# Routing of a mixture-of-experts block: TensorE's rank and placing matmuls behind later projections, other tiles scaled on GpSimd, the first half's totals summed ahead

## The chip, the cores and the metric

The kernel runs on one Trainium2 chip, on all 8 of its cores, each with one sequence of the batch of 8. The cores exchange nothing. The metric is the device time of the slowest core in microseconds (us). A core has TensorE (PE, matmuls and transposes), VectorE (DVE), ScalarE (ACT), GpSimd (POOL) and SyncE (SP, which only issues transfers). Each engine runs its own list of instructions in order, and the lists meet at semaphores.

## The reference, cut to what matters

The part before routing (projections, sparse attention, pooling, gates) is not touched. What follows chooses for each row one of 4 groups and in it the best 2 of 8 experts:

```python
    h = h + merged @ w_out[l]
    h = h + _hier_moe(_rmsnorm(h, norm2_g[l]), w_group_router[l], b_group_router[l],
...
def _hier_moe(u, w_gr, b_gr, w_er, b_er, w_gate, w_up, w_down):
...
    g_sel = jnp.argmax(g_logits, axis=-1)                                   # top-1 group
...
    e_sel = jnp.take_along_axis(e_logits, g_sel[:, None, None], axis=1)[:, 0]  # (N,E)
    top_v, top_i = lax.top_k(e_sel, TOP_E)
    p_e = jax.nn.softmax(top_v, axis=-1)
...
        hg = jax.nn.silu(jnp.einsum('nd,edf->nef', uf, w_gate[g])) * jnp.einsum('nd,edf->nef', uf, w_up[g])
        y = y + jnp.einsum('nef,efd->nd', hg * gate[:, g, :, None], w_down[g])
```

## The kernel before, in words

The core's 2048 rows are 16 tiles of 128 rows. The kernel gives each expert up to 192 rows (`CAP`), so routing has to find for every row which two experts it goes to, at which rank among that expert's rows, and has to turn this into lists of row numbers by which an indirect transfer gathers rows from `urow_d` in HBM.

The stage `route` walks the tiles in the order `WALK` (below, tile t is the one at place t of that order, 0 to 15). For each tile, spread over several turns of a loop over t that stands in each engine's program:

- TensorE projects it with `w_out` (16 matmuls of 512 columns, two halves, into one of three banks: the join, L1665). VectorE adds each half to `h` (L1568). The join of half i waits until half i-3 is added (`s_add` at i-2), since they share a bank.
- ScalarE squares and sums the tile (L1430) and takes the root (L1432). VectorE inverts it (L1552).
- The normalised row `xn2` is made in one of two ways: for even tiles by one instruction of VectorE (L1559), for odd tiles by a scaling on ScalarE into the single buffer `t32` (L1424) and a multiply with the gains on GpSimd (L1416). `x2_ready` waits for the one or the other.
- ScalarE sends `xn2` to HBM (L1438). TensorE transposes it (8 transposes, L1673), ScalarE copies the result (L1441), TensorE multiplies it by the router's weights (8 matmuls of 36 columns, L1681), and VectorE adds the bias: the tile's logits (L1572). `xn2` of tile u is transposed in turn u+2, its logits are made in turn u+3.

The router's decisions are made for half the tiles at a time. For the first half (tiles 0 to 7) VectorE's 30 small steps (`dve_route_half`: L1467 products and comparisons, L1470 reductions) are spread over the turns 11 to 14, nine places in each. After step 21 the table `hot` (row x expert, 0 or 1) is ready. TensorE then counts ranks (`pe_ranks`: one matmul with the triangle `tri_bf`, L1628, and seven with `ones_m`, L1635), which steps 26 to 29 read. Then VectorE builds a selection matrix for each tile and choice (`pick_rows`, L1541, 16 of them per half), and TensorE places the row numbers with two matmuls of 64 columns for each (`pe_place`, L1645 and L1646). `rsel` has 8 buffers, so a selection also waits for the placing 8 before it.

In TensorE's list the ranks of the first half stand at the end of turn 13, behind the router's matmuls and ahead of the join of tile 14. The first five placings stand at the end of turn 14, ahead of the join of tile 15, the next nine at the end of turn 15, the last two at the end of turn 16.

The second half (tiles 8 to 15) begins when the logits of tile 15 are there: the 30 steps, the ranks, now with eight further matmuls (L1631, 256 columns each) that add the counts of the first half's eight tiles, 16 selections, 16 placings. `routing_end` follows: three steps on VectorE for the overflow flag (`ovf`: is any rank 192 or more), the wait for the last placing, and 12 steps that turn the placings into the lists `idx_g` (step 10, L1613) and `idx_s`. GpSimd's gathers (`pull`, L1712) wait for `idx_g`, then TensorE's first transposes of gathered rows (`pe_turn`, L1763) open the stage `experts`: 32 experts, with gate, up and down matmuls (L1787, L1804), their weights streamed from HBM into four buffers by SyncE, which loads the next into a buffer once its user is done. The first three experts' weights are loaded during `route`, the fourth after the flag (step 15).

Of the kernel before, what the change touches and what calls it, by code (L numbers as in the profile page):

```python
# [19 lines left out]
NT = 16  # L20
# [309 lines left out]
def build(cap=CAP):  # L330
# [37 lines left out]
    with ExitStack() as es:  # L368
# [1000 lines left out]

        def x2_ready(w, t):  # L1370
            if t % 2 == 0:
                w.wait_ge(s_xdve, t // 2 + 1)
            else:
                w.wait_ge(s_xpool, t // 2 + 1)
# [30 lines left out]
        def pool_route(pool, w):  # L1405
            gates_ended(w)
            w.wait_ge(d_rc, 64)
            pool.tensor_copy(out=tri_bf, in_=rconst[:, 0:128]).then_inc(s_rset, 1)
            pool.memset(ones_m, 1.0).then_inc(s_rset, 1)
            pool.tensor_copy(out=iota_bf, in_=rconst[:, 128:384]).then_inc(s_rset, 1)  # L1410
            for t in range(1, NT, 2):
                w.wait_ge(s_t32, t // 2 + 1)
                if t >= 6:
                    w.wait_ge(d_ur[t % 6], 16 * (t // 6))
                    w.wait_ge(s_flip2, t - 5)
                pool.tensor_tensor(out=xn2[t % 6], in0=t32, in1=gbc[1], op=ALU.mult).then_inc(s_xpool, 1)  # L1416

        def act_route(act, w):
            gates_ended(w)
            for t in range(NT + 2):  # L1420
                if 1 <= t < NT + 1 and (t - 1) % 2 == 1:
                    w.wait_ge(s_hrs, t)
                    w.wait_ge(s_xpool, (t - 1) // 2)
                    act.activation(out=t32, in_=hacc[:, WALK[t - 1], :], func=AF.Identity,  # L1424
                                   scale=rstd2[:, WALK[t - 1]:WALK[t - 1] + 1]).then_inc(s_t32, 1)
# [118 lines left out]
        def dve_route(dve, w):  # L1544
            gates_ended(w)
            left = []
            for t in range(NT + 4):
                if 1 <= t < NT + 1:
# [4 lines left out]
                    if u % 2 == 0:  # L1553
                        w.wait_ge(d_rc, 64)
                        w.wait_ge(s_hrs, u + 1)
                        if u >= 6:
                            w.wait_ge(d_ur[u % 6], 16 * (u // 6))
                            w.wait_ge(s_flip2, u - 5)
                        dve.scalar_tensor_tensor(out=xn2[u % 6], in0=hacc[:, j, :], scalar=rstd2[:, j:j + 1], in1=gbc[1],  # L1559
                                                 op0=ALU.mult, op1=ALU.mult).then_inc(s_xdve, 1)  # L1560
# [29 lines left out]
        def routing_end(dve, w):  # L1590
# [8 lines left out]
            step(0, dve.tensor_tensor(out=mx1, in0=rank1, in1=rank2, op=ALU.max))  # L1599
            step(1, dve.tensor_reduce(out=rmax[:, 0:1], in_=mx1, axis=AX.X, op=ALU.max))  # L1600
            step(2, dve.tensor_scalar(out=ovf[:, 0:1], in0=rmax[:, 0:1], scalar1=float(cap), scalar2=None, op0=ALU.is_ge))
            w.wait_ge(s_place, 2 * NT)
            step(3, dve.tensor_copy(out=cc[:, :, 0:32], in_=la))
            step(4, dve.tensor_copy(out=cc[0:64, :, 32:48], in_=lc[0:64, :, :, 0]))
            step(5, dve.tensor_copy(out=cc[64:128, :, 32:48], in_=lc[64:128, :, :, 1]))
            step(6, dve.tensor_scalar(out=cw[:, 0, :], in0=cc[:, 0, :], scalar1=0.5, scalar2=FAR, op0=ALU.is_lt, op1=ALU.mult))
            step(7, dve.scalar_tensor_tensor(out=cw[:, 1, :], in0=cc[:, 1, :], scalar=128.0, in1=cc[:, 0, :], op0=ALU.mult,
                                             op1=ALU.add))
            step(8, dve.scalar_tensor_tensor(out=cw[:, 2, :], in0=cw[:, 1, :], scalar=-1.0, in1=cw[:, 0, :], op0=ALU.add,
                                             op1=ALU.add))  # L1610
            step(9, dve.tensor_scalar(out=cw[:, 1, :], in0=cc[:, 1, :], scalar1=15.5, scalar2=-2048.0, op0=ALU.is_ge,
                                      op1=ALU.mult))
            step(10, dve.tensor_tensor(out=idx_g, in0=cw[:, 1, :], in1=cw[:, 2, :], op=ALU.add))  # L1613
# [8 lines left out]
        def pe_ranks(pe, w, g):  # L1622
# [5 lines left out]
            pe.matmul(rkb, lhsT=tri_bf, rhs=hot[:, j0:j0 + NH].rearrange("p a b -> p (a b)"), start=True, stop=False)  # L1628
            if g == 1:
                for j in range(NH, NT):  # L1630
                    pe.matmul(rkb, lhsT=ones_m, rhs=mk_ap(hot, 32 * j, [[pstep(hot), 128], [0, NH], [1, 32]]),  # L1631
                              start=False, stop=False)
# [4 lines left out]
            last.then_inc(s_rank, 1)  # L1637

# [9 lines left out]

        def pe_first_routing(pe, w, n0, n1):
            for n in range(n0, n1):  # L1650
                if n == 22:
                    pe_ranks(pe, w, 0)
                elif 31 <= n < 31 + NT:
                    pe_place(pe, w, 0, n - 31)

        def pe_route(pe, w):
            gates_ended(w)
            for t in range(NT + 4):
                if t < NT:
                    j = WALK[t]  # L1660
                    for hh in range(2):
# [5 lines left out]
                        last.then_inc(s_join, 1)  # L1667
                if 2 <= t < NT + 2:
# [15 lines left out]
                if t >= NH + 3:  # L1684
                    pe_first_routing(pe, w, 9 * (t - NH - 3), 9 * (t - NH - 2))
            pe_first_routing(pe, w, 9 * (NT + 4 - NH - 3), 100)
# [3 lines left out]
            w.wait_ge(rv_t.sem, rv_t.at[('end', 2)])  # L1690
# [40 lines left out]
        def pool_experts(pool, w, x0, x1):  # L1731
            if x0 == 0:
                w.wait_ge(rv_t.sem, rv_t.at[('end', 10)])
# [40 lines left out]
        def pe_gate_up(pe, w, x_, i):  # L1774
# [4 lines left out]
            if x_ < 2:  # L1779
                w.wait_ge(s_add, 2 * NT)  # L1780
                w.wait_ge(s_ut2, NT)
                w.wait_ge(rv_t.sem, rv_t.at[('end', 15 if x_ else 5)])
# [9 lines left out]
        def pe_down(pe, w, y_, sub):  # L1792
# [4 lines left out]
            w.wait_ge(rv_t.sem, rv_t.at[('end', 5)])  # L1797
# [507 lines left out]
```

## Time and profile before

| | us |
|---|---|
| before, median of 3 runs | 1279.49 |
| lowest and highest of the 3 | 1267.2 and 1285.61 |
| the profiled execution's own time | 1270.48 |
| its span, slowest core (core 3) | 1268.9 |
| spans of the other cores | 1248.2 to 1265.6 |

The page of the profile, of core 3: busy time of the engines, then the span in 40 slices of 31.7 us each.

```profile
PE 968.9 (76%) x7254; PEld 562.0 (44%) x7254; DVE 758.7 (60%) x1255; ACT 669.8 (53%) x1022; POOL 507.2 (40%) x925
...
PE   1888778888999889797799999896466978788000
...
DVE  2647388999898989876323433357522333233695
...
PEclk9989898999999999898989999998668898888555
DMA  9603487566556566589999450262249999996895
```

A digit is the busy share of a slice in tenths; PEclk is TensorE's granted clock in tenths of full speed. The stage `route` runs from about 808 to 932 us, the slices 26 to 29 (counted from 1); the experts follow until about 1173.

### The profile page before, as it was taken

Reading aid. Unit: us, or ns where it says so; the run is one execution under the profiler, and the core shown is the slowest. Engines: PE = TensorE matmul, PEld = TensorE weight load, DVE = VectorE, ACT = ScalarE, POOL = GpSimd, SP = SyncE. Lnnn points to the kernel's source line nnn. Section 1 sums busy time; section 2 is a strip of 40 time slices with the busy share of each in tenths; the row PEclk is TensorE's granted clock in tenths of the full one; section 3 lists DMA queues with packets and bytes.
Section 4 is the critical chain, followed back from the end, with each engine's and each line's share of the span. In section 5 each row is a group of like instructions: output and inputs, shape, how many; then the busy total and the mean of one; then the engine's idle time right before and its main releaser. Section 6 shows DMA issues by size and latency. Waiting matters only on the chain.

```text
span 1268.9 us, 22953 instructions; the slowest of 8 cores (1248.2 to 1268.9 us)
## 1 busy us (share of the span) xinstructions
PE 968.9 (76%) x7254; PEld 562.0 (44%) x7254; DVE 758.7 (60%) x1255; ACT 669.8 (53%) x1022; POOL 507.2 (40%) x925
## 2 busy tenths in 40 slices
PE   1888778888999889797799999896466978788000
PEld 1554433443545455565544444343355756565000
DVE  2647388999898989876323433357522333233695
ACT  4944777887878988585622222365122533333342
POOL 1128676555566766577511100022034343342122
PEclk9989898999999999898989999998668898888555
DMA  9603487566556566589999450262249999996895
GB/s 195 161 2 40 51 97 100 93 97 101 84 84 93 93 99 92 79 119 120 128 169 114 63 73 1 92 230 111 75 154 322 291 313 306 313 312 234 263 328 219
DMA packets 72141, 187.53 MB, mean 148 GB/s; under 512 B 16696, under 2 KB 28472, under 8 KB 65872
## 3 DMA queue, kind: packets, MB, share of 16 engines
q0 software_dynamic: 49136, 87.35, 41.9%
q1 hardware_dynamic: 18272, 86.05, 21.8%
q10 hardware_dynamic: 4608, 12.58, 2.5%
q8 instruction: 63, 1.03, 0.3%
q14 instruction: 62, 0.51, 0.1%
HBM read 222.93 MB, written 88.08 MB: 245 GB/s over the span
## 4 chain that ended last, share of the span: by engine, by line
PE 49%; DMA 14%; issue 11%; ACT 10%; DVE 8%; POOL 6%; ACTq 0%; POOLq 0%; SPq 0%; DVEq 0%
PE ps L1313 9%; DMA R<-u_rows,R 8%; DMA R<-y_rows 4%; PE ps L1099 4%; PE ps L1787 4%; PE ps L1080 4%; PE ps L1082 4%; ACT R L1130 3%; PE ps L1804 3%; PE ps L1041 3%; PE ps L1665 3%; PE ps L1302 2%; PE ps L1307 2%; PE ps L821 2%; PE ps L1026 2%
## 5 line engine op out<-in xcount | busy, mean ns | idle before, releaser
L1236 DVE TENSOR_SCALAR_CACHE_REDUCE R<-R 128x656 bf16<-128x656 f32 (+14 forms) x240 | 335.5, 1425 | 51.1 <-POOL R L989 47.8
L1169 ACT ACTIVATE R<-ps,R 128x1024 bf16<-128x1024 f32 x152 | 168.1, 1115 | 53.3 <-PE ps L1082 43.1
L1130 ACT ACTIVATE R<-ps 128x800 bf16<-128x800 f32 (+14 forms) x176 | 142.8, 846 | 26.8 <-PE ps L1026 18.7
L1901 DVE COPY R<-ps 128x512 f32<-128x512 f32 x64 | 44.2, 690 | 128.4 <-PE ps L1804 127.5
L1080 PE MATMUL ps<-R 128*128 128x512 bf16 x304 | 117.8, 387 | 2.8 <-ACT R L1169 2.3
L1082 PE MATMUL ps<-R 128*128 128x512 bf16 x304 | 117.6, 387 | 0.0
L985 POOL TENSOR_SCALAR R<-R 128x1 f32<-128x1 f32 x240 | 78.1, 325 | 98.6 <-DVE R L1236 95.5
L1313 PE MATMUL ps<-R 128*128 128x512 bf16 x512 | 116.9, 382 | 0.0
L1787 PE MATMUL ps<-R 128*128 128x192 bf16 x1024 | 105.0, 261 | 8.4 <-issue 7.6
L1787 PEld LDWEIGHTS ps<-R 128*128 128x128 bf16 x1024 | 91.9, 104 | 31.5 <-issue 24.5
L1332 DVE TENSOR_TENSOR R<-R,ps 128x512 f32<-128x512 f32 x64 | 44.0, 688 | 103.5 <-ACT R L1322 71.2
L1041 PE MATMUL ps<-R 128*128 128x400 bf16 (+14 forms) x352 | 90.6, 348 | 19.6 <-ACT R L1130 17.5
L989 POOL TENSOR_SCALAR R<-R 128x1 f32<-128x1 f32 x225 | 86.1, 383 | 39.1 <-POOL R L985 38.0
L1099 PE MATMUL ps<-R 128*128 128x129 bf16 x1216 | 94.5, 223 | 8.0 <-ACT R L1169 6.4
L1099 PEld LDWEIGHTS ps<-R 128*128 128x128 bf16 x1216 | 76.7, 99 | 34.1 <-issue 28.2
L1313 PEld LDWEIGHTS ps<-R 128*128 128x128 bf16 x512 | 50.5, 99 | 61.6 <-issue 2.1
L1720 POOL DMA_INDIRECT y_rows<-R x32 | 31.9, 996 | 108.6 <-DVE R L1901 73.3
L1804 PE MATMUL ps<-R 128*128 128x512 bf16 (+1 forms) x256 | 72.4, 407 | 1.7 <-ACT R L1866 1.6
L1763 PE MATMUL ps<-R 128*128 128x128 bf16 x384 | 36.8, 255 | 45.4 <-DMA R<-u_rows,R 44.1
L1866 ACT COPY R<-ps 128x512 f32<-128x512 f32 x64 | 37.4, 584 | 62.8 <-PE ps L1804 61.1
L1026 PE MATMUL ps<-R 32*128 32x400 bf16 (+14 forms) x352 | 60.3, 349 | 12.5 <-ACT R L1130 6.9
L1843 ACT COPY R<-ps 128x1024 bf16<-128x1024 bf16 x32 | 31.7, 1014 | 65.3 <-PE ps L1763 65.2
(205 smaller groups left out, 1761.7 us busy)
## 6 DMA issues: line engine op xcount, KB each, us to landing
R<-expert_bf SPq DMA_DIRECT2D x32, 1024.0 KB, 10.8
R<-x SPq DMA_DIRECT2D x32, 512.0 KB, 6.0
expert_bf<-w_eg POOLq DMA_DIRECT2D x32, 512.0 KB, 6.2
expert_bf<-w_eu POOLq DMA_DIRECT2D x32, 512.0 KB, 6.4
expert_bf<-w_ed POOLq DMA_DIRECT2D x32, 512.0 KB, 6.4
R<-expert_bf SPq DMA_DIRECT2D x32, 512.0 KB, 11.9
R<-y_rows SPq DMA_DIRECT2D x16, 1024.0 KB, 29.6
out<-R ACTq DMA_DIRECT2D x16, 512.0 KB, 12.1
```

The source lines that it names most:

```text
L989: pool.tensor_scalar(out=mids[:, n:n + 1], in0=dds[:, n - 1:n], scalar1=Wc[:, n:n + 1], scalar2=mids[:, n - 1:n], op0=ALU.subtract, op1=AL ...
L1026: last = pe.matmul(wide[:, 512 * i:512 * i + c1 - c0], lhsT=iqT_all[32 * a_:32 * a_ + 32, g_, 128 * j:128 * (j + 1)], rhs=ikT[32 * a_:32 * ...
L1041: last = pe.matmul(banks[PSS][:, 0:c1 - c0], lhsT=diag2[p % 2][:, h, :], rhs=rbuf[ITEM_AT[(p, k)] % 2][:, i, 0:c1 - c0], start=(h == 0), s ...
L1080: pe.matmul(o, lhsT=cnT[:, kc0:kc0 + 128], rhs=qabs2[p % 2][:, 4 * q:4 * q + 4, :], start=True, stop=False)
L1082: last = pe.matmul(o, lhsT=mask, rhs=mk_ap(ident_bf, 0, [[pstep(ident_bf), 128], [0, 4], [1, 128]]), start=False, stop=True)
L1099: done = pe.matmul(acc[:, c0:c0 + 129], lhsT=pT[g // 2 % 2][:, h0:h0 + 128], rhs=ckeys[:, KEYS[p][ci], 0:129], start=False, stop=last and ...
L1130: act.activation(out=rbuf[at % 2][:, :, 0:c1 - c0], in_=v3(pairs[plan.place[('index', p, k)]][:, 0:1024], 512)[:, :, 0:c1 - c0], func=AF.R ...
L1169: act.activation(out=pT[n % 2], in_=pairs[plan.place[('logit', n)]][:, 0:1024], func=AF.Exp, scale=ATTN_SCALE, bias=negsh[:, p % 2:p % 2 + ...
L1236: dve.tensor_scalar(out=junk2[p % 2][:, 0:S], in0=score3[p % 3][:, 0:S], scalar1=mids[:, n - 1:n], scalar2=None, op0=ALU.is_ge, op1=ALU.ad ...
L1313: last = pe.matmul(banks[set_ + 2 + i][:, 0:512], lhsT=wt[:, kc, n4 * 128:(n4 + 1) * 128], rhs=uT[:, kc, c0:c0 + 512], start=(kc == 0), st ...
L1787: last = pe.matmul(banks[2 + 2 * (x_ % 2) + i][:, CAP * fh:CAP * (fh + 1)], lhsT=wbuf[x_ % 4][:, c_:c_ + 128], rhs=xTm[x_ % 4][:, kc, :], ...
L1804: last = pe.matmul(banks[6 + hh][lo:hi, 0:512], lhsT=hd[:, f, t0:t1_], rhs=wt[:, c_:c_ + 512], start=(f == 0), stop=(f == 1))
```

## The change

Five edits, all within the stage `route` and its end:

1. Tiles 12 and 14 get their `xn2` by ScalarE and GpSimd instead of VectorE; tile 15 gets it by VectorE instead (`X2_DVE`, `X2_POOL`). GpSimd's multiplies are then for 1, 3, 5, 7, 9, 11, 12, 13, 14: nine instead of eight, four of them for tiles in a row.
2. TensorE's ranks of the first half stand behind the join of tile 14 and ahead of the transposes of tile 12.
3. Its first five placings stand behind the join of tile 15, ahead of the transposes of tile 13. The other placings stay.
4. The eight matmuls with the first half's totals stand behind the last placing of the first half, ahead of the transposes of tile 15, and start the sum that the second half's ranks go on with.
5. In `routing_end` the three overflow steps stand behind `idx_g`, so that they are the steps 8 to 10; `idx_g` is step 7. The waits on these step numbers follow.

```diff
             return mk_ap(ap, 0, [[pr, 128], [1, NT], [0, n]])
+        X2_DVE = [0, 2, 4, 6, 8, 10, NT - 1]
+        X2_POOL = [t for t in range(NT) if t not in X2_DVE]
+
         def x2_ready(w, t):
-            if t % 2 == 0:
-                w.wait_ge(s_xdve, t // 2 + 1)
+            if t in X2_DVE:
+                w.wait_ge(s_xdve, X2_DVE.index(t) + 1)
             else:
-                w.wait_ge(s_xpool, t // 2 + 1)
+                w.wait_ge(s_xpool, X2_POOL.index(t) + 1)
         def load_gu_w(sp, x_):
...
             pool.tensor_copy(out=iota_bf, in_=rconst[:, 128:384]).then_inc(s_rset, 1)
-            for t in range(1, NT, 2):
-                w.wait_ge(s_t32, t // 2 + 1)
+            for i, t in enumerate(X2_POOL):
+                w.wait_ge(s_t32, i + 1)
                 if t >= 6:
...
             for t in range(NT + 2):
-                if 1 <= t < NT + 1 and (t - 1) % 2 == 1:
+                if t - 1 in X2_POOL:
                     w.wait_ge(s_hrs, t)
-                    w.wait_ge(s_xpool, (t - 1) // 2)
+                    w.wait_ge(s_xpool, X2_POOL.index(t - 1))
                     act.activation(out=t32, in_=hacc[:, WALK[t - 1], :], func=AF.Identity,
...
                     dve.reciprocal(out=rstd2[:, j:j + 1], in_=rstd2[:, j:j + 1]).then_inc(s_hrs, 1)
-                    if u % 2 == 0:
+                    if u in X2_DVE:
                         w.wait_ge(d_rc, 64)
...
             w.wait_ge(rv_t.sem, rv_t.at[(1, ROUTE_PER_HALF - 1)])
-            step(0, dve.tensor_tensor(out=mx1, in0=rank1, in1=rank2, op=ALU.max))
-            step(1, dve.tensor_reduce(out=rmax[:, 0:1], in_=mx1, axis=AX.X, op=ALU.max))
-            step(2, dve.tensor_scalar(out=ovf[:, 0:1], in0=rmax[:, 0:1], scalar1=float(cap), scalar2=None, op0=ALU.is_ge))
             w.wait_ge(s_place, 2 * NT)
-            step(3, dve.tensor_copy(out=cc[:, :, 0:32], in_=la))
-            step(4, dve.tensor_copy(out=cc[0:64, :, 32:48], in_=lc[0:64, :, :, 0]))
-            step(5, dve.tensor_copy(out=cc[64:128, :, 32:48], in_=lc[64:128, :, :, 1]))
-            step(6, dve.tensor_scalar(out=cw[:, 0, :], in0=cc[:, 0, :], scalar1=0.5, scalar2=FAR, op0=ALU.is_lt, op1=ALU.mult))
-            step(7, dve.scalar_tensor_tensor(out=cw[:, 1, :], in0=cc[:, 1, :], scalar=128.0, in1=cc[:, 0, :], op0=ALU.mult,
+            step(0, dve.tensor_copy(out=cc[:, :, 0:32], in_=la))
+            step(1, dve.tensor_copy(out=cc[0:64, :, 32:48], in_=lc[0:64, :, :, 0]))
+            step(2, dve.tensor_copy(out=cc[64:128, :, 32:48], in_=lc[64:128, :, :, 1]))
+            step(3, dve.tensor_scalar(out=cw[:, 0, :], in0=cc[:, 0, :], scalar1=0.5, scalar2=FAR, op0=ALU.is_lt, op1=ALU.mult))
+            step(4, dve.scalar_tensor_tensor(out=cw[:, 1, :], in0=cc[:, 1, :], scalar=128.0, in1=cc[:, 0, :], op0=ALU.mult,
                                              op1=ALU.add))
-            step(8, dve.scalar_tensor_tensor(out=cw[:, 2, :], in0=cw[:, 1, :], scalar=-1.0, in1=cw[:, 0, :], op0=ALU.add,
+            step(5, dve.scalar_tensor_tensor(out=cw[:, 2, :], in0=cw[:, 1, :], scalar=-1.0, in1=cw[:, 0, :], op0=ALU.add,
                                              op1=ALU.add))
-            step(9, dve.tensor_scalar(out=cw[:, 1, :], in0=cc[:, 1, :], scalar1=15.5, scalar2=-2048.0, op0=ALU.is_ge,
+            step(6, dve.tensor_scalar(out=cw[:, 1, :], in0=cc[:, 1, :], scalar1=15.5, scalar2=-2048.0, op0=ALU.is_ge,
                                       op1=ALU.mult))
-            step(10, dve.tensor_tensor(out=idx_g, in0=cw[:, 1, :], in1=cw[:, 2, :], op=ALU.add))
+            step(7, dve.tensor_tensor(out=idx_g, in0=cw[:, 1, :], in1=cw[:, 2, :], op=ALU.add))
+            step(8, dve.tensor_tensor(out=mx1, in0=rank1, in1=rank2, op=ALU.max))
+            step(9, dve.tensor_reduce(out=rmax[:, 0:1], in_=mx1, axis=AX.X, op=ALU.max))
+            step(10, dve.tensor_scalar(out=ovf[:, 0:1], in0=rmax[:, 0:1], scalar1=float(cap), scalar2=None, op0=ALU.is_ge))
             step(11, dve.tensor_tensor(out=cw[:, 2, :], in0=cw[:, 1, :], in1=cw[:, 2, :], op=ALU.add))
...
             w.wait_ge(rv_t.sem, rv_t.at[(g, 21)])
-            pe.matmul(rkb, lhsT=tri_bf, rhs=hot[:, j0:j0 + NH].rearrange("p a b -> p (a b)"), start=True, stop=False)
-            if g == 1:
-                for j in range(NH, NT):
-                    pe.matmul(rkb, lhsT=ones_m, rhs=mk_ap(hot, 32 * j, [[pstep(hot), 128], [0, NH], [1, 32]]),
-                              start=False, stop=False)
+            pe.matmul(rkb, lhsT=tri_bf, rhs=hot[:, j0:j0 + NH].rearrange("p a b -> p (a b)"), start=(g == 0), stop=False)
             for j in range(j0, j0 + NH - 1):
...
             last.then_inc(s_rank, 1)
+
+        def pe_first_totals(pe, w):
+
+            for j in range(NH, NT):
+                pe.matmul(banks[RKB][:, 0:256], lhsT=ones_m, rhs=mk_ap(hot, 32 * j, [[pstep(hot), 128], [0, NH], [1, 32]]),
+                          start=(j == NH), stop=False)
         def pe_place(pe, w, g, n):
...
                       stop=sp_).then_inc(s_place, 1)
-
-        def pe_first_routing(pe, w, n0, n1):
-            for n in range(n0, n1):
-                if n == 22:
-                    pe_ranks(pe, w, 0)
-                elif 31 <= n < 31 + NT:
-                    pe_place(pe, w, 0, n - 31)
         def pe_route(pe, w):
...
                         last.then_inc(s_join, 1)
+                if t == NH + 6:
+                    pe_ranks(pe, w, 0)
+                elif t == NH + 7:
+                    for n in range(5):
+                        pe_place(pe, w, 0, n)
                 if 2 <= t < NT + 2:
...
                     last.then_inc(s_rlog, 1)
-                if t >= NH + 3:
-                    pe_first_routing(pe, w, 9 * (t - NH - 3), 9 * (t - NH - 2))
-            pe_first_routing(pe, w, 9 * (NT + 4 - NH - 3), 100)
+                if t == NH + 7:
+                    for n in range(5, 14):
+                        pe_place(pe, w, 0, n)
+                elif t == NH + 8:
+                    for n in range(14, NT):
+                        pe_place(pe, w, 0, n)
+                    pe_first_totals(pe, w)
             pe_ranks(pe, w, 1)
...
                 pe_place(pe, w, 1, n)
-            w.wait_ge(rv_t.sem, rv_t.at[('end', 2)])
+            w.wait_ge(rv_t.sem, rv_t.at[('end', 10)])
             w.wait_ge(s_lg, NT)
...
             if x0 == 0:
-                w.wait_ge(rv_t.sem, rv_t.at[('end', 10)])
+                w.wait_ge(rv_t.sem, rv_t.at[('end', 7)])
                 w.wait_ge(s_flip2, NT)
...
                 w.wait_ge(s_ut2, NT)
-                w.wait_ge(rv_t.sem, rv_t.at[('end', 15 if x_ else 5)])
+                w.wait_ge(rv_t.sem, rv_t.at[('end', 15 if x_ else 2)])
             w.wait_ge(s_hid if i else s_sil, x_ - 1)
...
             w.wait_ge(d_wdn[y_ % 4], 16 * (y_ // 4 + 1))
-            w.wait_ge(rv_t.sem, rv_t.at[('end', 5)])
+            w.wait_ge(rv_t.sem, rv_t.at[('end', 2)])
             lo, hi = (0, 128) if sub == 0 else (p0, p0 + 64)
```

TensorE's list, at the turns 13 and 14: the join is the x16 row, the ranks the rows of falling width, the transposes x8 of 128 columns, the router x8 of 36. Before:

```order
L1665 MATMUL ps<-R 128x512 x16
L1673 MATMUL ps<-R 128x128 x8
L1681 MATMUL ps<-R 128x36 x8
L1628 MATMUL ps<-R 128x256
L1635 MATMUL ps<-R 128x224
...
L1635 MATMUL ps<-R 128x32
L1665 MATMUL ps<-R 128x512 x16
```

In the changed kernel:

```order
L1663 MATMUL ps<-R 128x512 x16
L1676 MATMUL ps<-R 128x128 x8
L1684 MATMUL ps<-R 128x36 x8
L1663 MATMUL ps<-R 128x512 x16
L1631 MATMUL ps<-R 128x256
L1634 MATMUL ps<-R 128x224
...
L1634 MATMUL ps<-R 128x32
L1676 MATMUL ps<-R 128x128 x8
```

The second join of the piece, that of tile 14, now stands ahead of the ranks.

VectorE's list, turn 13: reciprocal, scaling of tile 12, the two adds of tile 13, logits, then the routing steps 18 to 25. Before:

```order
L1552 RECIPROCAL R<-R 128x1
L1559 SCALAR_TENSOR_TENSOR R<-R 128x1024
L1568 TENSOR_TENSOR R<-ps,R 128x512 x2
L1572 TENSOR_TENSOR R<-ps,R 128x36
L1467 TENSOR_TENSOR R<-R 128x64
L1467 TENSOR_TENSOR R<-R 128x256 x3
L1467 TENSOR_TENSOR R<-R 128x8x32 x4
```

In the changed kernel:

```order
L1555 RECIPROCAL R<-R 128x1
L1571 TENSOR_TENSOR R<-ps,R 128x512 x2
L1575 TENSOR_TENSOR R<-ps,R 128x36
L1470 TENSOR_TENSOR R<-R 128x64
L1470 TENSOR_TENSOR R<-R 128x256 x3
L1470 TENSOR_TENSOR R<-R 128x8x32 x4
```

The scaling is gone from this place; all else stands as it did.

TensorE's list once more, from the transposes of tile 14 on, before:

```order
L1673 MATMUL ps<-R 128x128 x8
L1681 MATMUL ps<-R 128x36 x8
L1645 MATMUL ps<-R 128x64
L1646 MATMUL ps<-R 128x64
...
L1673 MATMUL ps<-R 128x128 x8
L1681 MATMUL ps<-R 128x36 x16
L1628 MATMUL ps<-R 128x256
L1631 MATMUL ps<-R 128x256 x8
L1635 MATMUL ps<-R 128x224
```

In the changed kernel:

```order
L1676 MATMUL ps<-R 128x128 x8
L1684 MATMUL ps<-R 128x36 x8
L1650 MATMUL ps<-R 128x64
L1651 MATMUL ps<-R 128x64
...
L1641 MATMUL ps<-R 128x256 x8
L1676 MATMUL ps<-R 128x128 x8
L1684 MATMUL ps<-R 128x36 x16
L1631 MATMUL ps<-R 128x256
L1634 MATMUL ps<-R 128x224
```

The totals (256 columns x8) moved from the second half's ranks to ahead of the transposes of tile 15.

## Rows read from the trace of the kernel before

**Rows 1.** core 3, engines in two stretches: PE, PEld, DVE, ACT, POOL busy (instructions), clock, DMA.

```profile
867.00:878.50 11.50, 5.09 (x49) 2.90 (x49) 9.90 (x25) 5.17 (x9) 2.35 (x1) 0.82 0.06 24
932.60:1186.00 253.40, 195.32 (x1664) 147.20 (x1664) 76.92 (x138) 86.81 (x134) 91.66 (x91) 0.86 0.89 284
```

**Rows 2.** timeline of TensorE: start, duration, [idle before <- releaser].

```profile
867.56 3.61 PE L1665 MATMUL ps<-R 128*128 128x512 bf16 x16
...
872.29 0.36 PE L1681 MATMUL ps<-R 128*128 128x36 bf16 x8
878.46 0.37 PE L1628 MATMUL ps<-R 128*128 128x256 bf16 x1 [5.81 <-DVE R L1467]
...
887.34 0.19 PE L1645 MATMUL ps<-R 128*128 128x64 bf16 x1 [2.81 <-DVE R L1541]
...
888.25 5.11 PE L1665 MATMUL ps<-R 128*128 128x512 bf16 x16
...
900.95 0.21 PE L1645 MATMUL ps<-R 128*128 128x64 bf16 x1 [2.86 <-DVE R L1541]
...
901.37 1.05 PE L1673 MATMUL ps<-R 128*128 128x128 bf16 x8
...
913.04 1.91 PE L1631 MATMUL ps<-R 128*128 128x256 bf16 x8
...
921.38 0.24 PE L1646 MATMUL ps<-R 128*128 128x64 bf16 x1
```

**Rows 3.** timeline of VectorE, the same columns.

```profile
867.44 1.29 DVE L1568 TENSOR_TENSOR R<-ps,R 128x512 f32<-128x512 f32 x2
...
868.75 2.65 DVE L1467 TENSOR_TENSOR R<-R 128x64 f32<-128x64 f32 x2
...
874.01 1.28 DVE L1559 SCALAR_TENSOR_TENSOR R<-R 128x1024 bf16<-128x1024 f32 x1 [0.24 <-DVE R L1552]
...
876.51 3.92 DVE L1467 TENSOR_TENSOR R<-R 128x64 f32<-128x64 f32 x8
...
882.22 0.69 DVE L1568 TENSOR_TENSOR R<-ps,R 128x512 f32<-128x512 f32 x1 [1.71 <-PE ps L1665]
...
894.27 1.84 DVE L1541 TENSOR_SCALAR R<-R 128x256 bf16<-128x256 bf16 x9
...
898.66 2.34 DVE L1541 TENSOR_SCALAR R<-R 128x256 bf16<-128x256 bf16 x2 [0.27 <-issue]
...
904.34 0.20 DVE L1572 TENSOR_TENSOR R<-ps,R 128x36 f32<-128x36 f32 x1 [1.37 <-PE ps L1681]
...
915.81 0.42 DVE L1467 TENSOR_TENSOR R<-R,ps 128x256 f32<-128x256 f32 x1 [0.96 <-PE ps L1635]
...
921.99 0.23 DVE L1603 COPY R<-ps 128x64 f32<-128x64 f32 x1 [0.17 <-DVE R L1601]
```

**Rows 4.** timeline of GpSimd.

```profile
868.96 2.35 POOL L1416 TENSOR_TENSOR R<-R 128x1024 bf16<-128x1024 f32 x1 [7.45 <-ACT R L1424]
882.02 2.38 POOL L1416 TENSOR_TENSOR R<-R 128x1024 bf16<-128x1024 f32 x1 [10.70 <-ACT R L1424]
898.38 2.34 POOL L1416 TENSOR_TENSOR R<-R 128x1024 bf16<-128x1024 f32 x1 [13.98 <-ACT R L1424]
925.69 1.14 POOL L1712 DMA_INDIRECT R<-u_rows,R  x1 [24.97 <-DVE R L1616]
```

**Rows 5.** timeline of ScalarE: the scaling ahead of GpSimd's last pass.

```profile
896.96 1.16 ACT L1424 ACTIVATE R<-R 128x1024 f32<-128x1024 f32 x1
```

**Rows 6.** core 0, first and last start of the experts' transposes and down matmuls.

```profile
L1763 PE MATMUL ps<-R x384: 219/226/314, 927.3 to 1138.4; 128*128 128x128 bf16 x192
...
L1804 PE MATMUL ps<-R x226: 376/379/634, 939.8 to 1156.1; 128*64 128x512 bf16 x64, 128*128 128x512 bf16 x49
```

**Rows 7.** core 3, the same.

```profile
L1763 PE MATMUL ps<-R x384: 216/227/314, 932.6 to 1155.0; 128*128 128x128 bf16 x192
...
L1804 PE MATMUL ps<-R x256: 376/379/634, 945.2 to 1172.7; 128*128 128x512 bf16 x64, 128*64 128x512 bf16 x64
```

## The prediction

> **What bounds the kernel now.** I read the page's slices first: in slices 26 to 29 both TensorE's and the transfers' digits fall, and nothing else is at 9. So this stretch is bound by no engine's throughput but by who waits for whom. The windows then split it. From 867 to 878.5 VectorE is busy for 9.90 of 11.5 us and TensorE for 5.09 [rows 1]; the experts' stage behind it moves 284 GB/s with the DMA at 0.89 and is another matter. The timelines of the four engines then give the chain. TensorE stands three times for VectorE: 5.81 us ahead of the first half's ranks, 2.81 ahead of the first five placings, 2.86 ahead of the last two [rows 2]. Behind the first two stands a join that has no need of what it waits for. The same pattern is on all eight cores' timelines.
>
> Two more things are to be seen. First, TensorE's clock drops after such a stand: tile 13's join took 3.61 us, tile 15's, right behind the 2.81 us, 5.11 [rows 2]. Second, GpSimd's pass over a tile, 2.35 us [rows 4], stops VectorE. Two products of 64 columns took 2.65 us at 868.75 [rows 3], and ended at 871.40, just after the pass of 868.96 to 871.31 [rows 4]; eight such steps, seven of them wider, took 3.92 [rows 3], so two should take about 0.6. The selections at 898.66 took 2.34 for two [rows 3], under the pass of 898.38, where nine took 1.84 at 894.27 [rows 3]. The add at 882.22, which reads PSUM, took its plain 0.69 under the pass of 882.02 [rows 3, 4].
>
> The Trainium skill ("SBUF — State Buffer", section "Who interferes with whom") has this as a rule: a VectorE instruction with two SBUF inputs, or a tensor_scalar in a two-port mode, and a GpSimd instruction that reads SBUF lock each other out, whichever starts second waits for all of the other, and a reduction never does. The trace agrees: held at 868.75 (2.65) and at 898.66 (2.34), not held at 882.22 (0.69). The rule speaks against giving GpSimd more tiles where VectorE is the late one; of reductions under a pass no run here shows anything yet, and with the rule the sum below stays 6.1, where with reductions held it would be 4.2.
>
> **The change, replayed from 872.65 us**, where tile 10's router matmuls end (872.29 + 0.36) [rows 2] and TensorE has the ranks next.
>
> *Step 1, `hot`.* Without tile 12's scaling (1.28 at 874.01, after a 0.24 gap) [rows 3] the adds of tile 13 start right behind the reciprocal that ended at 873.77, as they do in the turn before (867.44) [rows 3]; steps 18 to 25 start at about 875.05 instead of 876.51. But the scaling goes to ScalarE at 873.9, and GpSimd starts 1.42 us behind ScalarE's start (896.96 to 898.38) [rows 4, 5]: its pass lies at 875.3 to 877.6 and stops step 19. Steps 19 to 21 at 0.49 each (3.92/8) [rows 3] then end at 879.1. Before, the ranks started at 878.46 [rows 2]. So `hot` comes 0.6 later: what VectorE sheds (1.5) is more than taken back by the hold (2.1).
>
> *Step 2, the join of tile 14 ahead of the ranks.* It runs in the time that was idle: half one from 872.65, half two behind tile 13's first add (874.4), done at 876.3. It is hidden entirely; without the 5.81 us it would cost its 3.6. The ranks start at 879.1. They have 1152 columns against the totals' 2048, which took 1.91 [rows 2], so about 1.1. With tile 12's transposes and tile 11's router (0.9) TensorE reaches the join of tile 15 at about 881.1 instead of 888.25 [rows 2]. I give it 5.1 again, as TensorE has stood for 2.8: done at 886.2 instead of 893.4.
>
> *Step 3, turn 14 on VectorE.* Step 25 ends at 881.1, the adds of tile 14 need no wait (1.3), steps 26 to 29 run to 884.7, the five selections to 885.7. GpSimd's pass for tile 13 lies at 882.8 to 885.1. The products of steps 26 and 28 read PSUM, as the add that was not held; for the two reductions there is no row. If they are held, it costs up to 1.9; nearest is the add, also with one SBUF input, so I take 0, and 0.4 for the selections: 886.1. The placings now stand behind the join and wait for nothing (2.81 saved).
>
> *Step 4, turn 15.* Tile 14's pass on GpSimd lies at 887.8 to 890.1. Selections 5 to 13 are due at 888.3 and are held: they end at 891.9 (0.1 and 1.84 behind the pass), placings at 892.2. Queued behind them on TensorE are tile 14's transposes and tile 13's router, to 893.1. VectorE meanwhile scales tile 15 itself (892.3 to 893.6), then logits and the last two selections, 894.2. With no pass of GpSimd here the third wait of 2.86 is gone. Placings end at 894.6.
>
> *Step 5, the totals.* Eight matmuls of 256 columns now stand ahead of tile 15's transposes, and here nothing hides them: I take 1.8 (1.91 is what they took behind a long stand of TensorE; with the clock at 2.4 instead of 1.2 GHz half of it, the bound below). Tile 15's transposes start at 896.4 instead of 901.37, and its logits 2.97 later (904.34 - 901.37) [rows 2, 3], at 899.35. **5.0 us sooner.**
>
> *Step 6, the second half.* The totals' 1.9 are gone from its ranks, but VectorE waits only 0.96 for them [rows 3], of which 0.1 is the usual gap: **0.85**. The overflow steps move behind `idx_g`. The copy that reads the placings started at 921.99 [rows 3]; the last placing (921.38 + 0.24) [rows 2] ended at 921.62, so it can start at about 921.75: **0.25**. The flag comes some 0.8 later against `idx_g`; the fourth expert's weights wait for it, and VectorE's steps 11 to 14, TensorE's one matmul and the 7 us from GpSimd's first gather at 925.69 [rows 4] to the first transposes at 932.6 [rows 7] cover that; uncovered it would cost 0.8.
>
> Sum: 5.0 + 0.85 + 0.25 = **6.1 us**, at the first gathers. The experts' loads are each started by an earlier expert's end, so I carry the shift through to the end: 1270.48 - 6.1 = 1264.4 for an execution like the profiled one. That one is 9 below the median of the three runs; the four executions shown have the median 1275.0, and from it I get 1268.9. I say 1269.
>
> **Bounds of the sum.** Most: if no pass meets VectorE's work, 2.1 in step 1, 0.4 in step 3 and some 1.8 in step 4 come back, and the totals at full clock give 0.9: a gain of 11. Least: reductions held (1.9) and the join of tile 15 slower still (3.61 at full clock is 7.2 at half, 2.1 more; the passes cover part): a gain of 2.5.
>
> **The rivals.** (a) *The passes and the totals eat it.* Four passes in a row on GpSimd, each stopping VectorE for 2.1, against three waits of TensorE removed. For it: VectorE is busy for 9.90 of 11.5 and is the late one. Against: the joins no longer queue behind it. Gain 0 to 3: 1272 to 1275. The change not doing what it says is this case too: if join 14's second half were held by the adds past 879, ranks and placings would shift with it.
>
> (b) *No collisions, full clock.* Gain 8 to 11: 1264 to 1267. For it: the moments of step 3 and 4 are uncertain by a microsecond. Against: step 1's collision starts from rows.
>
> (c) *Slower: the experts' stage takes it back with interest.* From first transposes to last down matmul, core 3 needs 240.1 us (932.6 to 1172.7) [rows 7] and core 0 228.8 (927.3 to 1156.1) [rows 6] for like work. With the DMA at 0.89 it is transfers that meet or miss each other which make this. The spread is 11.3; if the new start makes the slowest core's stage longer by more than 6.1, the kernel is slower, by up to 5: 1275 to 1280. For it: the cores that start early do not end early in proportion. Against: all cores shift alike.
>
> **How the numbers follow.** The forecast (gain 4 to 8) gets 0.60, (a) 0.12, (b) 0.10, (c) 0.13, and 0.05 is for what I don't see. The executions shown spread over 18.4 us, half of it on either side of 1269 is 1260 to 1278; the cases' ends widen it to 1257 to 1281. All cases lie within 2% (25 us, about what a measurement of this kernel can tell from no change): 0.96 for that, 0.02 on each side for a case that none of these rows shows.
>
> **What would show it.** Step 1: VectorE's products of turn 13 take about 6 us for eight instead of 3.92, the ranks start 0.6 later against the tile's reciprocal. Step 2: tile 14's join lies ahead of the ranks, and the idle time ahead of the ranks is near 2.8, not 5.81. Steps 3 and 4: no wait ahead of the first placings, one of about 2.5 ahead of the sixth. Step 5: from the end of tile 10's router matmuls to the logits of tile 15, 26.7 instead of 31.7. Step 6: no VectorE wait for the ranks. The prediction is wrong if reductions are stopped too, if a different pass comes to lie on the chain, or if the experts' stage of the slowest core changes by more than the shift.

## The result and the profile after

| | before | changed |
|---|---|---|
| median of 20 runs, us | 1276.61 | 1263.39 |
| lowest of 20 | 1267.2 | 1257.86 |
| the profiled execution's own time | 1270.48 | 1259.23 |
| span of its slowest core | 1268.9 (core 3) | 1257.7 (core 0) |

The ratio of the changed kernel to the one before is 0.9921, 95% interval 0.9893 to 0.9949: 10.1 us faster, between 6.5 and 13.7. The medians in the table also hold the executions in which the cores of a die ran at a lower clock (up to 1367.81), which the ratio leaves out. A second measurement of the same kernel, among the experiments, gave 0.9932 (0.9901 to 0.9962). The forecast was 6.1 us.

TensorE's timeline of the changed kernel, core 0 (start, duration, [idle before <- releaser]), answers to [rows 2]:

```profile
870.28 3.61 PE L1663 MATMUL ps<-R 128*128 128x512 bf16 x16
...
875.01 0.36 PE L1684 MATMUL ps<-R 128*128 128x36 bf16 x8
875.22 1.89 PE L1663 MATMUL ps<-R 128*128 128x512 bf16 x8
877.31 1.89 PE L1663 MATMUL ps<-R 128*128 128x512 bf16 x8 [0.20 <-DVE R L1571]
881.88 0.27 PE L1631 MATMUL ps<-R 128*128 128x256 bf16 x1 [2.69 <-DVE R L1470]
...
883.12 3.61 PE L1663 MATMUL ps<-R 128*128 128x512 bf16 x16
888.07 0.19 PE L1650 MATMUL ps<-R 128*128 128x64 bf16 x1 [1.34 <-DVE R L1544]
...
890.62 0.21 PE L1650 MATMUL ps<-R 128*128 128x64 bf16 x1 [0.64 <-DVE R L1544]
...
892.92 0.21 PE L1650 MATMUL ps<-R 128*128 128x64 bf16 x1 [2.03 <-DVE R L1544]
...
896.74 1.90 PE L1641 MATMUL ps<-R 128*128 128x256 bf16 x8
898.42 1.06 PE L1676 MATMUL ps<-R 128*128 128x128 bf16 x8
```

The join of tile 14, in two halves, now fills what was the wait of 5.81 us ahead of the ranks; 2.69 of it are left. Tile 15's join is 3.61 long, not 5.11. The totals (L1641) stand right ahead of the last transposes and take 1.90.

VectorE's timeline, core 0, answers to [rows 3]:

```profile
877.78 6.07 DVE L1470 TENSOR_TENSOR R<-R 128x64 f32<-128x64 f32 x8
...
885.13 0.41 DVE L1470 TENSOR_TENSOR R<-R,ps 128x256 f32<-128x256 f32 x1
885.64 0.42 DVE L1473 TENSOR_REDUCE R<-R 128x8 f32<-128x256 f32 x1
886.16 0.42 DVE L1470 TENSOR_TENSOR R<-R,ps 128x256 f32<-128x256 f32 x1
886.69 0.42 DVE L1473 TENSOR_REDUCE R<-R 128x8 f32<-128x256 f32 x1
...
890.20 3.95 DVE L1544 TENSOR_SCALAR R<-R 128x256 bf16<-128x256 bf16 x9
...
901.40 0.20 DVE L1575 TENSOR_TENSOR R<-ps,R 128x36 f32<-128x36 f32 x1 [1.02 <-PE ps L1684]
...
912.09 0.42 DVE L1470 TENSOR_TENSOR R<-R,ps 128x256 f32<-128x256 f32 x1 [0.17 <-DVE R L1470]
...
918.00 0.22 DVE L1603 COPY R<-ps 128x64 f32<-128x64 f32 x1 [0.52 <-PE ps L1651]
```

And GpSimd's, which answers to [rows 4]: the passes over the tiles 12, 13 and 14, and the first gather.

```profile
878.05 2.35 POOL L1419 TENSOR_TENSOR R<-R 128x1024 bf16<-128x1024 f32 x1 [4.01 <-ACT R L1427]
885.49 2.35 POOL L1419 TENSOR_TENSOR R<-R 128x1024 bf16<-128x1024 f32 x1 [5.09 <-ACT R L1427]
890.35 2.35 POOL L1419 TENSOR_TENSOR R<-R 128x1024 bf16<-128x1024 f32 x1 [2.51 <-ACT R L1427]
921.70 1.14 POOL L1719 DMA_INDIRECT R<-u_rows,R  x1 [29.00 <-DVE R L1617]
```

The pass of 878.05 makes the eight products of turn 13 last 6.07 instead of 3.92, the pass of 890.35 makes nine selections last 3.95 instead of 1.84. The pass of 885.49, which ends at 887.84, lies over a reduction, the second product that reads PSUM and a second reduction, and all three keep their 0.42. (The first such product was ending as the pass began.)

**Milestones.** The stage's start differs between cores and executions (803 to 817 us), but distances from it do not: on all eight cores of a profile they agree to 0.3 us up to the first gather. So I read, for each core, the first or last start of a line (logits L1572 or L1575, and so on) less the first start of the join, and take the median of the eight cores. Behind the first gather the cores differ by 2 to 3 us, so the last row is rougher:

| us from the first join | before | changed | gain |
|---|---|---|---|
| first half's ranks | 69.8 | 70.5 | -0.7 |
| logits of tile 15 | 95.8 | 90.0 | 5.8 |
| second half's ranks | 104.3 | 98.6 | 5.7 |
| copy of the placings | 113.5 | 106.6 | 6.9 |
| first gather | 117.1 | 110.3 | 6.8 |
| experts' first gate-up matmul | 128.5 | 122.2 | 6.3 |

The rows of one core from which such a number comes, here core 3 before (last start of the logits 904.3, first start of the join 808.7):

```profile
L1572 DVE TENSOR_TENSOR R<-ps,R x16: 177/196/196, 828.4 to 904.3; 128x36 f32<-128x36 f32 x16
```

```profile
L1665 PE MATMUL ps<-R x256: 376/379/634, 808.7 to 893.0; 128*128 128x512 bf16 x128
```

### The profile page after: what moved, and what is told of

It reads as the page before. It is cut to its first block, busy times and chain, and to the rows that moved or that the text cites. A ratio compares the mean times of both kernels' runs of the same rounds, so it can differ in the third digit from the quotient of the medians.

```text
span 1257.7 us, 22954 instructions; the slowest of 8 cores (1244.2 to 1257.7 us)
## 1 busy us (share of the span) xinstructions
PE 964.7 (77%) x7254; PEld 556.4 (44%) x7254; DVE 759.4 (60%) x1254; ACT 672.3 (53%) x1023; POOL 512.6 (41%) x926
## 3 DMA queue, kind: packets, MB, share of 16 engines
q8 instruction: 63, 1.03, 0.3%
## 4 chain that ended last, share of the span: by engine, by line
PE 51%; DMA 12%; ACT 12%; issue 11%; DVE 7%; POOL 5%; ACTq 0%; SPq 0%; POOLq 0%; DVEq 0%; another core or an unknown queue 0%
PE ps L1313 9%; DMA R<-u_rows,R 6%; PE ps L1099 5%; DMA R<-y_rows 4%; PE ps L1794 4%; ACT R L1130 4%; PE ps L1080 4%; PE ps L1041 4%; PE ps L1082 4%; PE ps L1811 3%; PE ps L1026 2%; PE ps L1302 2%; PE ps L1307 2%; PE ps L1050 2%; ACT R L1169 2%
## 5 line engine op out<-in xcount | busy, mean ns | idle before, releaser
L1082 PE MATMUL ps<-R 128*128 128x512 bf16 x304 | 115.8, 381 | 0.0
L1041 PE MATMUL ps<-R 128*128 128x400 bf16 (+14 forms) x352 | 93.7, 359 | 19.2 <-ACT R L1130 17.0
L1794 PE MATMUL ps<-R 128*128 128x192 bf16 x1024 | 100.6, 254 | 6.8 <-issue 6.1
L1794 PEld LDWEIGHTS ps<-R 128*128 128x128 bf16 x1024 | 88.2, 101 | 29.2 <-issue 22.1
L1099 PEld LDWEIGHTS ps<-R 128*128 128x128 bf16 x1216 | 77.5, 99 | 34.2 <-issue 27.8
L1313 PEld LDWEIGHTS ps<-R 128*128 128x128 bf16 x512 | 50.4, 99 | 61.5 <-issue 1.9
L1719 POOL DMA_INDIRECT R<-u_rows,R x48 | 49.5, 1031 | 47.2 <-DVE R L1617 29.0
L1322 ACT ACTIVATE R<-ps 128x512 f32<-128x512 f32 x32 | 19.1, 597 | 88.8 <-PE ps L1313 88.8
```

The costliest lines, as they stand in the source:

```text
L1041: last = pe.matmul(banks[PSS][:, 0:c1 - c0], lhsT=diag2[p % 2][:, h, :], rhs=rbuf[ITEM_AT[(p, k)] % 2][:, i, 0:c1 - c0], start=(h == 0), s ...
L1082: last = pe.matmul(o, lhsT=mask, rhs=mk_ap(ident_bf, 0, [[pstep(ident_bf), 128], [0, 4], [1, 128]]), start=False, stop=True)
L1099: done = pe.matmul(acc[:, c0:c0 + 129], lhsT=pT[g // 2 % 2][:, h0:h0 + 128], rhs=ckeys[:, KEYS[p][ci], 0:129], start=False, stop=last and ...
L1313: last = pe.matmul(banks[set_ + 2 + i][:, 0:512], lhsT=wt[:, kc, n4 * 128:(n4 + 1) * 128], rhs=uT[:, kc, c0:c0 + 512], start=(kc == 0), st ...
L1794: last = pe.matmul(banks[2 + 2 * (x_ % 2) + i][:, CAP * fh:CAP * (fh + 1)], lhsT=wbuf[x_ % 4][:, c_:c_ + 128], rhs=xTm[x_ % 4][:, kc, :], ...
```

## The experiments

Two questions: which edit gives the 5.8 and which takes, and does a shift of the routing's end arrive in full at the end of the kernel? Theory A of the first: the order of TensorE's list gives the gain, and GpSimd's additional passes cost VectorE more than they spare it. Its rival: the moved scalings are needed. The first question is decided by the milestones, which the profile of a repeat gave again to 0.1 us; the total decides the second. Runs 2, 3, 4 and 10 have no ratio of the totals.

**1. TensorE's order alone.** The kernel before with only this, totals left in `pe_ranks`:

```diff
+                if t == NH + 6:
+                    pe_ranks(pe, w, 0)
+                elif t == NH + 7:
+                    for n in range(5):
+                        pe_place(pe, w, 0, n)
                 if 2 <= t < NT + 2:
...
-                if t >= NH + 3:
-                    pe_first_routing(pe, w, 9 * (t - NH - 3), 9 * (t - NH - 2))
-            pe_first_routing(pe, w, 9 * (NT + 4 - NH - 3), 100)
+                if t == NH + 7:
+                    for n in range(5, 14):
+                        pe_place(pe, w, 0, n)
+                elif t == NH + 8:
+                    for n in range(14, NT):
+                        pe_place(pe, w, 0, n)
```

> The kernel before with only TensorE's order changed: the first half's ranks behind the join of tile 14, its first five placings behind the join of tile 15. Scaling of tiles, totals and the flag's steps as before. Measured from the stage's first join to the logits of tile 15 (before 95.8 us, changed kernel 90.0 on the median core). Theory A (the gain is the order, and the moved scalings cost VectorE more by GpSimd's holds than they shed): 89.5, as good as the whole change or better, ranks at 69.8 as before; the last pass of GpSimd (tile 15) still holds two selections. Theory B (the moved scalings are needed for the gain): 92 to 94. Total against before: A 0.993 to 0.996, B 0.997 to 0.999.

Measured: ranks 69.8, logits of tile 15 89.6, copy 107.2, first gather 110.9; total 0.995 (0.9908 to 0.9992). Theory A. The order alone brings the logits 6.2 us sooner, more than the whole change (5.8). The total does not tell A from B, since its interval holds both; the milestone does. Which of the two moves, the ranks or the placings, gives how much of the 6.2 was not separated. VectorE's timeline, core 3, shows what is left of GpSimd's last pass: two selections at 1.93.

```profile
889.52 1.84 DVE L1541 TENSOR_SCALAR R<-R 128x256 bf16<-128x256 bf16 x9
...
894.40 1.93 DVE L1541 TENSOR_SCALAR R<-R 128x256 bf16<-128x256 bf16 x2 [0.27 <-issue]
```

**2. The scalings alone.** The kernel before with this and the indices that follow from it:

```diff
+        X2_DVE = [0, 2, 4, 6, 8, 10, NT - 1]
+        X2_POOL = [t for t in range(NT) if t not in X2_DVE]
```

> The kernel before with only the scalings moved (12 and 14 to GpSimd, 15 to VectorE). Theory A: ranks at 70.5 instead of 69.8 from the first join (hold of 2.1 against 1.5 shed), logits of tile 15 about 1.3 earlier than before (94.5), from the last tile alone. Theory B: ranks at 69 or sooner, logits 3 or more earlier.

Measured: ranks 70.5, logits 95.6, copy 113.3. The 0.7 at the ranks is theory A's; the gain at the logits is 0.2, less than the 1.3 that I gave it. TensorE's timeline of core 7 shows why: the wait ahead of the ranks is longer (6.52 us), so tile 14's join, still behind them, starts later and takes 5.72 us, where the kernel before has 4.42. Tile 15's takes 5.30 (before 5.11).

```profile
880.37 0.37 PE L1631 MATMUL ps<-R 128*128 128x256 bf16 x1 [6.52 <-DVE R L1470]
...
881.33 5.72 PE L1668 MATMUL ps<-R 128*128 128x512 bf16 x16
...
891.46 5.30 PE L1668 MATMUL ps<-R 128*128 128x512 bf16 x16
```

Tile 14's join in the kernel before, core 3:

```profile
879.42 4.42 PE L1665 MATMUL ps<-R 128*128 128x512 bf16 x16
```

**3. The totals put back** into the second half's ranks of the changed kernel:

```diff
+            if g == 1:
+                for j in range(NH, NT):
+                    pe.matmul(rkb, lhsT=ones_m, rhs=mk_ap(hot, 32 * j, [[pstep(hot), 128], [0, NH], [1, 32]]),
+                              start=False, stop=False)
...
-                    pe_first_totals(pe, w)
```

> The changed kernel without the move of the totals: the eight matmuls of 256 columns stand in the second half's ranks again. Theory A (where they were put they delay the transposes of tile 15 by all of their 1.7 us, and take away only the 0.9 that VectorE waited): logits of tile 15 at 88.3 instead of 90.0, the copy of the placings at 105.8 instead of 106.6, so the move costs 0.8. Theory B (they run in a gap of TensorE): logits at 90.0, copy at 107.5.

Measured: logits 88.5, copy 105.9. Theory A: the move costs 1.5 us at the logits, gives 0.8 behind them, and so costs 0.7.

Runs 1 and 3 also price the overflow steps. Both have the totals in the second half's ranks; the copy comes 17.6 behind the logits with these steps ahead of it (run 1) and 17.4 with them behind `idx_g` (run 3): 0.2 us.

**4. Tiles 12 and 14 on VectorE again**, tile 15 left there:

```diff
-        X2_DVE = [0, 2, 4, 6, 8, 10, NT - 1]
+        X2_DVE = [0, 2, 4, 6, 8, 10, 12, 14, 15]
```

> The changed kernel with tiles 12 and 14 scaled on VectorE again, tile 15 on VectorE too. Theory A (a pass of GpSimd holds VectorE's products and selections for 2.1 us, the scaling costs VectorE 1.5): ranks at 69.8 instead of 70.5, logits of tile 15 at 88.6 instead of 90.0. Theory B (what VectorE sheds is worth more): ranks at 70.5 or later, logits at 91 or later.

Measured: ranks 69.8, logits 89.3, copy 105.9. Theory A in sign, with 0.7 instead of 1.4, which is no more than the 0.7 at the ranks. In turn 15, on core 0 of each, VectorE's nine selections end 1.5 us sooner after tile 10's router matmuls than in the changed kernel (17.2 against 18.8), but its last two start only 0.75 sooner (19.91 against 20.66): in between, TensorE now stands 0.77 us for ScalarE (L1444) ahead of the transposes of tile 14.

**5. The totals where TensorE waits**, in the changed kernel:

```diff
                 if t == NH + 7:
+                    pe_first_totals(pe, w)
                     for n in range(5, 14):
                         pe_place(pe, w, 0, n)
                 elif t == NH + 8:
                     for n in range(14, NT):
                         pe_place(pe, w, 0, n)
-                    pe_first_totals(pe, w)
```

> The changed kernel with the eight totals matmuls put ahead of the sixth placing, where TensorE waits for a selection held by GpSimd's pass over tile 14. If that wait is idle time (theory: it is, about 2.5 us), the totals cost nothing there: logits of tile 15 at 88.4 from the first join instead of 90.0, copy of the placings at 105.0 instead of 106.6. Rival (what precedes the tile's transposes is ScalarE, so that the totals were hidden already): 90.0 and 106.6. The run without the totals' move has 88.5 and 105.9.

Measured: logits 88.5, copy 105.1; total 0.994 (0.9903 to 0.9976). The theory holds to 0.1 us. TensorE's timeline, core 3: the totals run ahead of the wait, and at a granted clock of 1.00, in 1.03 us. In the changed kernel they ran at 0.50, in 1.90.

```profile
894.16 1.03 PE L1641 MATMUL ps<-R 128*128 128x256 bf16 x8
897.24 0.19 PE L1650 MATMUL ps<-R 128*128 128x64 bf16 x1 [2.00 <-DVE R L1544]
```

**6. Both repairs** (runs 4 and 5 together):

> The same, and tiles 12 and 14 scaled on VectorE again. Theory (the two repairs add up): logits of tile 15 at 87.7, copy of the placings at 104.2, 2.4 us ahead of the changed kernel and 9.3 ahead of the kernel before; total 0.990 of before. Rival (TensorE's wait is shorter without GpSimd's hold, so that the totals do not fit): copy at 105 or later.

Measured: logits 87.7, copy 104.3, first gather 108.0, 2.3 us sooner than the changed kernel's; total 0.9926 (0.9894 to 0.9959). As forecast at the milestones. The total is above the forecast 0.990, which lies just in its interval, and can't be told from the changed kernel's (0.9932 on the same chip).

**7. A short delay** of the changed kernel's routing end, and **8. the changed kernel again** on the same chip:

```diff
             w.wait_ge(s_place, 2 * NT)
+            for k in range(13):
+                dve.tensor_copy(out=prod, in_=ohx[0][:, 0:NH]).then_inc(s_delay, 1)
+                w.wait_ge(s_delay, k + 1)
```

> The changed kernel with 13 dummy copies of 256 columns on VectorE, one after the other, ahead of the copy of the placings; they add time and change nothing of the output. They put the first gather back by about 6.9 us, to where the kernel before has it (117.1 from the first join). Theory A (a shift of the routing's end is carried through one to one): 6.9 us slower than the changed kernel, 0.997 of before. Theory B (an earlier start of the experts also makes their stage faster, by the 3 us that the measured gain has over the stage's): as slow as the kernel before, 1.000, 10 us slower than the changed kernel. Theory C (the stage takes part of it back): less than 4 us slower than the changed kernel.

> The changed kernel once more, on the same chip as the three others, as their measure. Theory A: 0.9945 of before (6.8 of 1275 us), theory B 0.992.

Measured: the first gather at 115.8, so the delay was 5.5 us, not 6.9; 1.0007 (0.9968 to 1.0047) against 0.9932. The difference, 0.0075 of 1278, is 9.6 us, with an error of some 6: it leans to theory B, excludes neither A nor B, and makes C unlikely. Run 8 itself, at 0.9932, lies between A's 0.9945 and B's 0.992 and decides nothing.

**9. A long delay**, 71 copies in place of 13:

> The changed kernel with 71 dummy copies on VectorE ahead of the copy of the placings instead of the 13 of the run before, which measured 5.5 us at the first gather (0.42 each): about 30 us at the first gather (140 from the first join). Theory A (the routing's end is carried one to one): 1.0167 of before, 30 us over the changed kernel. Theory B (each us of the routing's end costs 1.4 to 1.7 of the total, as the measured gain against the stage's and the short delay suggest): 42 to 51 us over it, 1.026 to 1.033. Theory C (part is taken back by the experts' stage): under 25 us, below 1.013.

Measured: first gather 138.9, 28.6 later than the changed kernel; total 1.016 (1.0135 to 1.0185). Against the mean of the changed kernel's two ratios, 0.9927, that is 0.0233, or 29.7 us of 1273. Theory A: 1.04 us of total per us of routing, with an error of some 0.15. Theory B's 42 to 51 is out, and so, narrowly, are theory C's 25 or less. The two ratios come from different chips, each against the kernel before on its own chip.

**10. GpSimd's pass over tile 12 done twice**:

```diff
+                if t == 12:
+                    pool.tensor_tensor(out=xn2[t % 6], in0=t32, in1=gbc[1], op=ALU.mult).then_inc(s_twice, 1)
+                    w.wait_ge(s_twice, 1)
                 pool.tensor_tensor(out=xn2[t % 6], in0=t32, in1=gbc[1], op=ALU.mult).then_inc(s_xpool, 1)
```

> The changed kernel with GpSimd's multiply of tile 12 done twice, one after the other, same output. It doubles the time in which GpSimd reads two operands beside VectorE's routing steps of turn 13. Theory (VectorE's products stand for as long as GpSimd's pass runs): the eight products of the turn take about 8.4 us instead of 6.07 and the ranks start at 72.9 from the first join instead of 70.5. Rival (the 2.15 us was a fixed loss at the start of the pass, or came from what else runs then): 6.1 and 70.5 as before, or half of it if VectorE gets in between the two passes.

Measured: ranks at 72.4. VectorE and GpSimd on core 3:

```profile
879.83 8.02 DVE L1474 TENSOR_TENSOR R<-R 128x64 f32<-128x64 f32 x8
```

```profile
880.09 2.35 POOL L1421 TENSOR_TENSOR R<-R 128x1024 bf16<-128x1024 f32 x1 [4.01 <-ACT R L1431]
882.58 2.34 POOL L1423 TENSOR_TENSOR R<-R 128x1024 bf16<-128x1024 f32 x1
```

The eight products take 8.02 (expected 8.4): 1.95 more for a second pass of 2.34. VectorE stands for nearly the length of each pass, one product getting through between them (0.14 us apart). It is no fixed loss.

## Why the prediction was right or wrong

**The sum.** The first gather came 6.8 us sooner, where the steps gave 6.1. The total came 10.1 sooner, in an interval that starts at 6.5; the long delay shows that routing time is carried about one to one, so 6.8 is what the change explains. An earlier end is carried as a later one is: run 1 is 6.2 us sooner at the first gather and 6.4 in total, run 5 8.3 and 7.7, run 6 9.1 and 9.5, each total with an error of 4 to 5. What the measured 10.1 has beyond 6.8 isn't settled; the experts' stage, from its first gate-up to the last down matmul, took 227.9 before and 226.0 after on the median core of one profile each, and 229 in the repeat of the changed kernel, so it moves by as much on its own. The prediction named a change of this stage on the slowest core by more than the shift as a sign of being wrong. From first transposes to last down matmul it took 240.1 before (core 3), 234.5 after (core 0) and 236.6 in the repeat (core 3): 5.6 and 3.5 less, under the shift but not small beside it, where the cores of the one profile before already differ by 11.3. Whether the change has a part in this is open. The median of 1263.39 lies in the range; the forecast of 1269 stood on the median of four executions, 1275.0, where that of 20 is 1276.61.

**Step 1** held: ranks 0.7 later (forecast 0.6), eight products 6.07 (about 6), the pass at 878.05 starting just as the second product is due. Run 10 shows the cause.

**Step 2** held but for the clock. Tile 14's join is hidden, done 3.8 us after the router matmuls of tile 10 (875.37 + 3.83 = 879.20; forecast 3.65), and the wait is 2.69 (forecast 2.8). The term that was mis-sized is "I give it 5.1 again, as TensorE has stood for 2.8"; the bounds of the sum, too, allowed for a slower join only, not for a faster one. Tile 15's join took 3.61, and the ranks 0.66 up to the end of the last (forecast 1.1). The granted clock stayed at 1.00. Of the 2.2 us that this gave at the join's end, 0.7 arrived at the logits (26.0 against 26.7 from the same router matmuls), since behind it VectorE, which from the adds of tile 14 (883.84) to the end of the nine selections has no wait, sets the pace.

**Step 3** held, and on the point for which there was no row: reductions are not held (0.42 each under the pass), as the sum had taken. The five selections took 1.49 instead of 1.07. But that "the placings wait for nothing" was wrong, since the join ended earlier: 1.34 is left.

**Step 4** held: nine selections 3.95, against 1.84 plus 2.1; a wait of 2.03 ahead of the held placing (forecast 2.5), the last two selections not held.

**Step 5** held in price: 1.5 exposed, where the prediction took 1.8; the matmuls themselves last 1.90. The prediction had placed these matmuls, correctly, where nothing hides them, but set the gain of step 6 in the sum beside it, without saying that the two together make the edit a loss: 0.7.

**Step 6**: 0.8 for the ranks (forecast 0.85), 0.2 for the flag (0.25).

**What the prediction did not see** is how the gain divides. It replayed only the whole, and so did not say that TensorE's order gives 6.2 by itself, that tile 15 on VectorE adds 1.9 (89.6 in run 1, 87.7 in run 6, if the totals cost nothing in run 6 as they cost nothing in run 5), that tiles 12 and 14 on GpSimd take back 0.8 (run 6 against run 5), the totals 0.7 at the end, and the flag gives 0.2: 6.2 + 1.9 - 0.8 - 0.7 + 0.2 = 6.8.

**Rivals.** (a), that the passes and the totals eat the gain, has its mechanisms right and its size wrong: together 1.5. (b), no collisions and full clock, forecast a gain of 8 to 11, and the measured 10.1 lies there; but the collisions happened, as the rows show, and the first gather moved by 6.8. Of its full clock the join of tile 15 had its share, the totals did not (0.50). (c), that the experts' stage takes the shift back, is out by run 9.

## What to carry to other kernels

When an in-order engine waits for a result that its next large piece of work does not need, put that work ahead of the wait first, and measure the rest of the change against that alone: here the order was worth 6.2 of 6.8 us, and two further moves, the totals' and that of tiles 12 and 14, were losses hidden under it. Before small work is moved "ahead of time", find the place where its engine really waits: eight matmuls cost 1.5 us ahead of the last tile's transposes and nothing one turn earlier. Before work is shifted to GpSimd to relieve VectorE, look at what VectorE runs at that moment: here GpSimd's passes held it up for longer (2.1 us) than the scaling had cost it (1.5).

## What the runs showed of the hardware

- A GpSimd multiply that reads two SBUF operands (2.35 us) held VectorE's products of two SBUF operands (2.1 us) and its bf16 comparisons with a per-row scalar (2.1), did not hold products with one operand in PSUM or reductions (0.42 us under the pass as without), and held twice as long when done twice. This is as the Trainium skill has it ("SBUF — State Buffer", section "Who interferes with whom"), reductions included.
- TensorE's clock after a stand is not told by the stand's length alone. Before, a stand of 2.81 us, with 6.1 us of work between it and the stand of 5.81, was followed by a granted clock of 0.50 within 0.7 us of further work. In the changed kernel one of 2.69 us, behind two joins with only short gaps, was not. The windows of the changed kernel, core 0 (span, PE busy (instructions), clock, DMA share, GB/s), show the clock at full over the stand (878 to 882), over the ranks and the join, and over 888 to 890. It is at 0.50 by 890.62, where the placings take 0.21 instead of 0.19; since the join TensorE had stood for 1.34 us, worked for 1.9 and stood for 0.64. So the fall comes ahead of the wait of 2.03 us, not behind it:

```profile
878.00:882.00 4.00, 1.31 (x8) 1.00 0.17 66
882.00:886.00 4.00, 4.00 (x38) 1.00 0.00 0
888.00:890.00 2.00, 1.89 (x26) 1.00 0.90 301
890.00:892.00 2.00, 0.27 (x2) 0.62 0.98 399
892.00:894.00 2.00, 1.07 (x12) 0.50 0.74 290
```

With the stand ahead of the ranks lengthened to 4.64 us in run 10, the seven further rank matmuls and the join behind them slowed (0.95 and 4.22 us against 0.55 and 3.61). Core 3:

```profile
885.88 0.37 PE L1635 MATMUL ps<-R 128*128 128x256 bf16 x1 [4.64 <-DVE R L1474]
886.04 0.95 PE L1638 MATMUL ps<-R 128*128 128x224 bf16 x7
...
887.94 4.22 PE L1667 MATMUL ps<-R 128*128 128x512 bf16 x16
```
